# Reordering pooling sums, root batches and first loads in a hybrid attention layer on 8 cores

**Trace summary.** One profiled execution on the slowest core, in us unless ns is written; L12 is line 12 of the kernel. 1 busy time (PEld: TensorE's weight loads), 2 busy tenths in 40 slices (PEclk: granted clock), 3 DMA queues, 4 the chain that ended last, 5 costly groups with the idle time before them and its releaser, 6 DMA issues.

```text
span 838.4 us, 14303 instructions; the slowest of 8 cores (832.8 to 838.4 us)
## 1 busy us (share of the span) xinstructions
PE 744.6 (89%) x4740; PEld 409.4 (49%) x4740; DVE 466.5 (56%) x700; ACT 369.0 (44%) x628; POOL 262.8 (31%) x269
## 2 busy tenths in 40 slices
PE   0368999976579999999788999999999999999997
PEld 0224555544234444455547446555555555544443
DVE  3036852453746755654344578888888888311111
ACT  3047656863354444432544464555555555200000
POOL 2224500611001110024343633644444444223322
PEclk9999999986689999999899999999999999999999
DMA  9998863983953997629576960964443333313111
GB/s 189 153 243 260 164 89 51 143 108 41 158 111 53 132 121 104 68 23 192 138 101 124 177 102 7 147 86 54 52 52 56 50 45 49 54 50 89 75 65 61
DMA packets 92955, 84.66 MB, mean 101 GB/s; under 512 B 7378, under 2 KB 84050, under 8 KB 92884
## 3 DMA queue, kind: packets, MB, share of 16 engines
q0 software_dynamic: 79664, 68.76, 55.8%
q1 hardware_dynamic: 13220, 14.99, 5.7%
HBM read 128.89 MB, written 10.49 MB: 166 GB/s over the span
## 4 chain that ended last, share of the span: by engine, by line
PE 74%; DMA 12%; ACT 4%; issue 4%; DVE 3%; POOL 2%; POOLq 0%; DVEq 0%; ACTq 0%
PE ps L840 17%; PE ps L857 13%; PE ps L844 9%; PE ps L751 7%; DMA sb_xin<-xp 5%; PE ps L764 3%; DMA sb_xres_p<-xp 3%; PE ps L640 2%; DMA sb_ring<-w_mod 2%; DMA sb_ring<-w_np 2%; PE ps L730 2%; PE ps L615 2%; PE ps L629 2%; PE ps L715 2%; PE ps L777 2%
## 5 line engine op out<-in xcount | busy, mean ns | idle before, releaser
L1048 DVE SCALAR_TENSOR_TENSOR sb_tab<-ps,sb_cvec,sb_tab 128x510 f32<-128x510 f32 (+1 forms) x264 | 196.2, 748 | 30.9 <-ACT sb_tab L1032 11.4
L840 PE MATMUL ps<-sb_hT_p,sb_ring 128*128 128x512 bf16 x704 | 155.9, 379 | 0.8 <-DVE sb_tab L1048 0.8
L1032 ACT ACTIVATE sb_tab<-ps,sb_cvec 128x512 f32<-128x512 f32 x132 | 102.3, 778 | 94.6 <-PE ps L840 61.5
L500 POOL TENSOR_TENSOR sb_actT<-sb_tab 128x512 bf16<-128x512 f32 x66 | 83.9, 1272 | 135.9 <-ACT sb_tab L1013 135.9
L857 PE MATMUL ps<-sb_ring,sb_actT 128*128 128x512 bf16 x528 | 114.1, 379 | 0.0
L840 PEld LDWEIGHTS ps<-sb_hT_p,sb_ring 128*128 128x128 bf16 x704 | 68.6, 98 | 79.4 <-issue 1.3
L857 PEld LDWEIGHTS ps<-sb_ring,sb_actT 128*128 128x128 bf16 x528 | 51.7, 98 | 62.1
L844 PE MATMUL ps<-sb_hT_s,sb_ring 128*128 128x258 bf16 x704 | 81.0, 273 | 1.0 <-DVE sb_tab L1048 1.0
L844 PEld LDWEIGHTS ps<-sb_hT_s,sb_ring 128*128 128x128 bf16 x704 | 68.3, 97 | 14.7 <-issue 1.3
L960 ACT ACTIVATE sb_PT<-ps 128x514 bf16<-128x514 f32 (+1 forms) x72 | 44.3, 615 | 60.5 <-PE ps L715 60.1
L1040 DVE TENSOR_TENSOR sb_ybuf<-ps,sb_GF 128x512 f32<-128x512 f32 x24 | 16.6, 691 | 95.7 <-PE ps L857 95.7
(11 more groups left out here) (179 smaller groups left out, 1073.8 us busy)
## 6 DMA issues: line engine op xcount, KB each, us to landing
sb_ring<-w_mod POOLq DMA_DIRECT2D x12, 1024.0 KB, 19.2
sb_ring<-w_up POOLq DMA_DIRECT2D x22, 512.0 KB, 9.0
sb_ring<-w_in POOLq DMA_DIRECT2D x18, 512.0 KB, 13.1
sb_xres_p<-xp POOLq DMA_DIRECT2D x8, 512.0 KB, 17.9
sb_ring<-w_down POOLq DMA_DIRECT2D x4, 1024.0 KB, 9.5
yp<-sb_ybuf SPq DMA_DIRECT2D x16, 256.0 KB, 2.0
sb_ring<-w_in POOLq DMA_DIRECT2D x3, 1024.0 KB, 20.5
sb_xring<-xs POOLq DMA_DIRECT2D x6, 512.0 KB, 35.2
```

Source lines behind the costliest of these rows:

```text
L500: e.tensor_tensor(out=dst, in0=tab[:, s, 0, :], in1=tab[:, s, 1, :], op=ALU.mult).then_inc(*inc("act.T", k))
L840: i = e.matmul(ps[:, b, :], lhsT=r[:, kc, o0:o0 + 128], rhs=hT_p[:, kc, t * 512:(t + 1) * 512], start=kc == 0, stop=kc == 7)
L1032: e.activation(out=dst, in_=src, func=AF.Identity, scale=cvc[:, ch, 1:2], bias=cvc[:, ch, 3:4]).then_inc(*inc("cv.%s0" % nm, k))
L1048: return e.scalar_tensor_tensor(out=out, in0=a, scalar=s, in1=b, op0=op0, op1=op1)
```

**Starting point.**

| | us |
|---|---|
| median of 3 runs (839.76 to 841.74) | 840.05 |
| profiled execution, whole | 839.97 |
| profiled execution, span of the slowest core | 838.4 |
| PE busy in the span | 744.6 |

**Computes.**

```python
sa, ca, ga, sf, cf, gf = _modulation(cond, w_mod, b_mod)   # silu(cond) @ w_mod + b_mod
h = _rms(x, norm_mix_g) * (1 + ca) + sa
p, q, k, v, gp, gn = jnp.split(h @ w_in, IN_SPLITS, axis=-1)   # q, k: per-head RMS norm
na = attend(q, k, v)            # prompts: dense; grids: 8 x 16 window + 512 cached keys
pool = _pool_mixer(p, ...)      # 4 channel groups, centred means over 2, 4, 8, 16 tokens, minus the token
x = x + ga * ((sigmoid(gp) * (pool @ w_pool_proj) + sigmoid(gn) * (na @ w_na_proj)) @ w_o)
h = _rms(x, norm_ffn_g) * (1 + cf) + sf
x = x + gf * _conv_ffn(h, w_up, conv_w, conv_b, w_down)
```

**Patch.**

1. Start: modulation units and key halves are asked for in the order 0, 2, key half 0, 1, 3, key half 1. PE sums units 0 and 2 first, and 1 and 3 between the two halves of the first four key products; DVE makes the gain G1 in two halves of features. Tokens 8 to 13 are asked for by POOL behind its work on key chunk 0.
2. Pooling sums: all prompt groups, then all grid groups; two steps at each place instead of one (Q stage) or three (sample attention). X(0) moves behind B(0, 1), X(1) behind D(0, 1).
3. Q stage, j = 3: CK takes the bank of R and stands behind the projection PS; PS takes its two bank pairs in the other order; PV of turn (3, 2) stands ahead of the last PS. The first `eb_load` waits for the scores (2, 3) instead of (3, 3), and stands ahead of the gate weights; the second waits for (3, 3) and PV (3, 2).
4. Late stage: NQ is the square sum alone; the roots (NR) and normalized chunks (NX) come for chunks 0 to 3 together behind oc = 2 and 4 to 7 together behind oc = 6, for 12 and 8 to 11 one by one as before. T2 of chunks 0 to 3 moves behind oc = 3 and between WO 4 and 5.

The core of the diff:

```diff
-POOLS = [("p", 0), ("p", 1), ("p", 2), ("s", 0), ("s", 1), ("s", 2), ("p", 3), ("s", 3)]
+POOLS = [(kind, g) for kind in "ps" for g in range(4)]
...
             if j < 3:
                 out.append(("Q", (j + 1, b)))
-            else:
-                out.append(("CK", b))
...
+            if (j, b) == (3, 3):
+                out.append(("PV", done))
+                done = None
             if j == 3 or b % 2:
                 out.append(proj.pop(0))
+            if j == 3:
+                out.append(("CK", b))
...
-                out += chain[:1]
-                chain = chain[1:]
+                out += chain[:2]
+                chain = chain[2:]
...
-        out += chain[:3]
-        chain = chain[3:]
+        out += chain[:2]
+        chain = chain[2:]
...
+    R = lambda a, b: [("NR", (a, b))] + [("NX", k) for k in range(a, b + 1)]
...
+    out += S(2, "BD") + [("NQ", 3)] + S(2, "AC") + R(0, 3) + S(3, "BD") + [("U", "g11")] + S(3, "AC") + [("U", "pn1"), ("T2", (0, 0)), ("WO", 4), ("T2", (0, 1)), ("T2", (0, 2)), ("WO", 5), ("T2", (0, 3))]
...
+    out += S(6, "BDAC") + R(4, 7) + S(7, "BDAC") + [("T2", (1, i)) for i in range(4)] + [("U", "up1"), ("WO", 12), ("U", "up2"), ("WO", 8), ("NQ", 12)] + R(12, 12)
...
-    banks = Turns(mod=one(0, 1, 2, 3), t0=one(4, 5, 6, 7), main1=one(0, 1, 2, 3, 4), x5=one(5), tr=one(6, 7),
-                  Q=one(2, 1, 0), R=one(6), PP=one(3), PS=[(2, 3), (0, 1)], S=[(4, 5)], O1=one(7), O2=[(6, 7)],
+    banks = Turns(mod=one(0, 1, 4, 5), t0=one(4, 5, 6, 7), main1=one(0, 1, 2, 3, 4), x5=one(5), tr=one(6, 7),
+                  Q=one(2, 1, 0), R=one(6), PP=one(3), PS=[(0, 1), (2, 3)], S=[(4, 5)], O1=one(7), O2=[(6, 7)],
...
-        for u in (0, 1, 2, 3):
-            mod_unit(u, u)
...
         for half in range(2):
+            mod_unit(half, half)
+            mod_unit(2 + half, 2 + half)
             f = slice(4 * half, 4 * half + 4)
...
-        for c in range(4, 14):
+        for c in range(4, 8):
             x_load(c)
...
                 e.tensor_copy(out=h8(kb[:, c % 2, :]), in_=kfc(c)).then_inc(*inc("K.kb", c))
+                if c == 0:
+                    for c2 in range(8, 14):
+                        x_load(c2)
...
-                e.wait_ge(*(at("S.mm", (3, 3)) if t == 0 else at("PV.mm", (3, 3))))
+
+                e.wait_ge(*(at("S.mm", (2, 3)) if t == 0 else at("S.mm", (3, 3))))
+                if t:
+                    e.wait_ge(*at("PV.mm", (3, 2)))
...
                     for half in range(2):
+                        if c == 0 and half == 1:
+                            mod_feat(1, "mod")
+                            mod_feat(3, "mod")
...
-                b = take("Q", ("CK", k), ("ck.KT", k))
+                b = take("R", ("CK", k), ("ck.KT", k))
...
-            e.wait_ge(*at("n.sq", (2, c)))
-            rsqrt(st_n[0:m, c % 8:c % 8 + 1], st_n[0:m, c % 8:c % 8 + 1], eps1[0:m, :], "n2", c)
...
+            if step == "NR":
+                for c in range(k[0], k[1] + 1):
+                    e.wait_ge(*at("n.sq", (2, c)))
+                m = 2 if k[0] == 12 else 128
+                st = st_n[0:m, k[0] % 8:k[1] % 8 + 1]
+                rsqrt(st, st, eps1[0:m, :], "n2", k[1])
```

More of the change, by code:

```diff
@@ L186, in _late_plan @@
     S = lambda oc, names: [("S" + n, oc) for n in names]
[L187 to L190, removed]
+    R = lambda a, b: [("NR", (a, b))] + [("NX", k) for k in range(a, b + 1)]
+    out = S(0, "BDAC") + S(1, "BD") + [("U", "g10")] + S(1, "AC") + [("WO", 0), ("WO", 1)] + [("U", "res%d" % t) for t in range(4, 8)] + [("NQ", 0), ("WO", 2), ("NQ", 1), ("WO", 3), ("NQ", 2)]
+    out += S(2, "BD") + [("NQ", 3)] + S(2, "AC") + R(0, 3) + S(3, "BD") + [("U", "g11")] + S(3, "AC") + [("U", "pn1"), ("T2", (0, 0)), ("WO", 4), ("T2", (0, 1)), ("T2", (0, 2)), ("WO", 5), ("T2", (0, 3))]
+    out += S(4, "BD") + [("NQ", 4), ("WO", 6), ("NQ", 5)] + S(4, "AC") + [("WO", 7), ("NQ", 6)] + S(5, "BD") + [("U", "up0"), ("NQ", 7)] + [("U", "res%d" % t) for t in range(8, 12)] + S(5, "AC")
+    out += S(6, "BDAC") + R(4, 7) + S(7, "BDAC") + [("T2", (1, i)) for i in range(4)] + [("U", "up1"), ("WO", 12), ("U", "up2"), ("WO", 8), ("NQ", 12)] + R(12, 12)
+    for k in range(8, 12):
+        out += ([("WO", k + 1)] if k < 11 else []) + [("NQ", k)] + R(k, k)
     return out
@@ L435, in pool_engine @@
         mod_unit(9, 3)
+        eb_load(0, 0)
         g_unit("p", 0, 0, 1)
         g_unit("p", 0, 1, 3)
-        eb_load(0, 0)
         row_unit(0, 0, 4)
@@ L578, in pe_engine @@
         e.wait_ge(*at("init.scb"))
-        for u in (0, 1, 2):
+        for u in (0, 2):
             mod_feat(u, "mod")
@@ L582, in pe_engine @@
         for step, c in kv_plan:
-            if step == "MOD":
-                mod_feat(c, "mod")
-            elif step == "T":
+            if step == "T":
                 norm_tr(c[0], c[1], "t0" if c[0] == 0 else "tr")
@@ L885, in act_engine @@
                 cond = 0 if g < 2 else 1
-                e.wait_ge(*at("mod.G1"))
+                e.wait_ge(*at("mod.G1", i // 2 if g == 0 else 1))
                 e.wait_ge(*at("n.tr", c))
@@ L1125, in dve_engine @@
                 g, i = c
-                if not mods_done:
-                    for u in (0, 1, 2, 3):
-                        mod_add(u)
-                    mod_G("mod.G1", G1F, 8, 0, 3)
-                    e.wait_ge(*at("mod.G1"))
-                    mods_done = True
+                if g == 0 and i % 2 == 0:
+                    h = i // 2
+                    f = slice(4 * h, 4 * h + 4)
+                    mod_add(h)
+                    mod_add(2 + h)
+                    e.wait_ge(*at("mod.add", 2 + h))
+                    for cond in range(2):
+                        ts(G1F[:, cond, f], modF[:, cond, 8 + 4 * h:12 + 4 * h], 1.0, ALU.add).then_inc(*inc("mod.G1a", (h, cond)))
+                        e.wait_ge(*at("mod.G1a", (h, cond)))
+                        m = tt(G1F[:, cond, f], G1F[:, cond, f], cvec[:, f], ALU.mult)
+                    m.then_inc(*inc("mod.G1", h))
+                    e.wait_ge(*at("mod.G1", h))
                 if not hT_act(g, i):
@@ L1258, in norm2_x @@
             st = st_n[0:m, c % 8:c % 8 + 1]
-            e.wait_ge(*at("rs", ("n2", c)))
+            e.wait_ge(*at("rs", ("n2", 3 if c < 4 else 7 if c < 8 else c)))
             ts(out, x_ap, st, ALU.mult).then_inc(*inc("n.xh", (2, c)))
@@ L1276, in dve_engine @@
                 wo_ev(k, 2 if k == 12 else 128, 0 if k < 8 else 1)
-            elif step == "NQ":
+            elif step == "NX":
                 if k == 12:
```

7 lines of the change are left out of this document (3 added, 4 removed).

**Forecast.** PE was taken to bound the kernel, busy 89% of the span, with losses at the start, 180 to 252 and 400 to 464. Gains 0 + 9.4 + 10.8 + 9.8 = 30.0 took 839.97 to 810.0 us; range 802 to 826.

**Effect.** The kernel now needs 3.0% less time.

The changed kernel takes 814.27 us (median of 4 runs, 813.72 to 815.36) against 839.90 before (4 runs); the ratio is 0.970, 95% interval 0.967 to 0.972. It is faster by 25.6 us; 30.0 were forecast, and 814.3 lies within the range. The profiled execution took 814.08 us, its span is 812.5 on core 0; lines from L539 of the kernel before on stand 10 to 23 lines later now (L687 is L700, L742 is L755, L814 is L827).

The account below looks back on a forecast made before the run.

Parts of the forecast that it names:

- the account of DVE's queue: Q stage: DVE's work from 166.47 laid end to end, 37.3 us, ending at 203.8 with the last quarter's attention scaling.
- part 1: Start: new order of loads gains 0, between a loss of 2 and a gain of 1.5 us.
- part 2: Q stage: waits for cached-key evictions go, next stage begins at 205.5 instead of 214.9; gain 9.4, between 5.9 and 12.5.
- part 3: Start of the sample attention: the 8.64 us stall before the pooled projection goes; gain 10.8, between 8.6 and 13.4.
- the second bias: Sample attention: second bias piece, used 13 attention steps in, has some 25 us to land with 3 MB ahead.
- part 4: Late stage: earlier tanh and weight requests 8.0, no table load before chunk 7's tanh 1.8; gain 9.8, between 5 and 10.3.
- the upper end, 1.5: Start: greatest gain allowed, 1.5 us, with one 512 KB transfer less ahead of token chunks 4 to 7.
- The named cause: Q stage: PE waits about 2 us before the second to fourth sample projections for cached-key evictions, sharing banks 0 to 2.
- the warm end (23.8): Start of the sample attention: work up to the gate piece takes 23.8 us with a warm start (6.0 + 17.8).
- Half clock (815.7): Rival: half clock stays, Q stage gives 5.9 and start of sample attention 8.6; 815.7 us, chance 0.18.
- The late weights binding as before (817.0): Rival, late stage: transfers come no earlier, their queue not being empty, part 4 gives 2.8; 817.0 us, chance 0.08.
- The slower rival: Rival, Q stage: pairs of pooling steps paid in full, 3.0 us more a turn over eight turns; 851 us, chance 0.04.

Follow-up runs that it names:

- A: Changed kernel with the start undone: modulation units 0 to 3 ahead of both key halves, tokens 8 to 13 behind chunk 7; 815.2 us.
- E: Changed kernel with cached keys back ahead of the projection, old bank-pair order and value-product place, keeping the new bank of R; 819.7 us.
- F: Changed kernel with only the bank of the cached keys undone (shared with the queries again), their new place kept; 818.6 us.
- C: Changed kernel with old order and pace of the pooling sums and old places of the pooled projections; 819.3 us.
- L: K with one pooling step per turn throughout the Q stage and three per attention step; 809.4 us.
- I: Changed kernel with one pooling step per turn instead of two in the last quarter of the Q stage; 813.2 us.
- D: Changed kernel with the late stage undone: root of each chunk behind its square sum, transposes of chunks 0 to 3 in old places; 822.5 us.
- G: Changed kernel with the second half of the projection weights asked for ahead of the second half of the gate weights; 809.2 us.
- H: Changed kernel with the second bias table asked for ahead of gate weights 0,0 and 0,1; 815.0 us.
- K: Changed kernel with the edits of G, H and I together; 805.2 us, ratio 0.958 to the kernel before.

**Why the prediction was right, and where it was off.**

The forecast was 810.0, the result 814.3. Direction and places were right, and no rival took the place of a whole part. Sizes were off, two steps on transfers failed, and the account of DVE's queue did not hold. On the slowest cores the 4.1 us between the gains, 30.0 and 25.9 in the spans, are made of -0.5 (part 1), -1.6 (part 2), +1.4 (part 3), -1.3 (mostly the second bias), -2.4 (part 4) and +0.4 behind. The median of the eight spans fell by 28.5 us, from 835.8 to 807.2: a typical core gained nearly what was forecast, while the spans, 5.6 us apart before, are 10.4 apart after.

- **Part 1, 0.** Right only on the two slowest cores: -0.5, with the square of token chunk 7 at 64.08 before and 64.04 after and PE's first transposes of these chunks at 66.92 and 67.53. On the median of the eight cores this square begins at 64.8 before, 64.4 in A and 63.1 after, and the first query product at 127.1, 127.4 and 125.6. So chunk 7 landed sooner, by about as much as the upper end, 1.5, allowed; what released it isn't shown.
- **Part 2, 9.4.** It came to 7.8 on the profiled core, and on the eight cores the stage ended at 203.9 to 208.6, median 205.8, for 205.5. The steps to that number were less good. DVE's queue, laid end to end up to the attention scaling behind all 18 pooling steps, was to end at 203.8; that scaling ended at 208.76 (the row at 208.32). From 166.99 on DVE was busy for 34.07 of these 41.77 us: its work was less than the 37.3 summed, but it waited in between, longest 2.31 us for the last projection. So "end to end" failed; DVE was to be over 90% busy and was 85 and 84% (12.72 of 15, 20.18 of 24). PE's last attention product came at 206.38, for 202.4 at full clock: the last projection, behind the wait of 3.42 us, took 3.73 us for 2.00, in a stretch at clock 0.50. That 205.5, chosen between 202.4 and 209, lies at the median is in part luck, as the stage also began earlier on the median core. The named cause was only partly right. The prediction put three of the waits down to the banks shared with the cached keys; E and F show that the new place, with the pair order and the value product, is the larger part, 10.4 alone, and the bank 6.3 alone.
- **Part 3, 10.8.** Mis-sized low: 12.2 (24.96 us up to the gate piece where 26.4 were forecast). The clock was 0.95 over 204 to 230, closer to the warm end (23.8) than the sum took it. The stall's cause, the sums, is shown by C and L.
- **The second bias table.** It had 26.4 us, near the 25 that were said (27.6 from issue to use, less the wait of 1.16). The step that failed is that this would do: the table took 27.37 us to land, behind the gate weights. PE waited 1.16 us on core 0, and 6.57 in I, where the stage started earlier.
- **Part 4, 9.8.** 7.4 on the profiled cores, 8.2 by D. The issue of the weights came 8.4 us earlier against the end of the sample attention, just as worked out (417.08 - 371.44 = 45.64, 390.56 - 353.30 = 37.26). The step that failed is what followed: less than 1 us of waiting was forecast, 4.24 came, for 3.18 before, and 1.64 more for sixteen products at half clock (1.88 + 1.85 for 1.05 + 1.04). PE came to these weights 13.9 us after their issue, 13.5 before, so an earlier issue alone could not end the wait. They took 17.7 us to land, 16.3 before; G shows that their place in the queue is the cause, and without it the time is 5.1 lower. The table loads did go: five in this stage, nine before.
- **The rivals.** Half clock (815.7) is nearer to the result than the forecast is, but not in kind: its loss was to be in parts 2 and 3 alike, and part 3 was warm. The late weights binding as before (817.0) came true in part: they were asked for as early as forecast and still waited for. The slower rival priced a pair of steps at 3.0 us more a turn; C has 7.8 in eight turns, 1.0 a turn, because they overlap.

The rule on table switches (the Trainium skill, ScalarE: Activation LUTs, What ACT_TABLE_LOAD costs) would have made the sum 807. The row at 389.75 shows the tanh 0.01 us behind the end of its load, so no drain is seen here either, and the measured time lies on the other side of the forecast. The rule that the half rate is the default and activity releases it (the Trainium skill, TensorE: Matmul & The Clock Gate, Part 1) agrees with 202.29 and 411.47, where products right behind a wait of 3 to 4 us took nearly twice as long.

**What to carry to other kernels.**

When work is moved to an earlier stage, price it in both: here the pairs of sums cost 7.8 us of one stage to save 12.7 in the next, and the best size seems to lie between. When a stage is made shorter, list the transfers used inside it or at its end, and take their landing time from the trace under load, not from bytes; the first transfer needed belongs first in the queue, and edits that seem to give nothing alone (H, I) may only be covered by the next wait. With several cores, read a stage on all of them, since the slowest core of a run is the one with the worst sum of such waits.

**What was not expected of the hardware.**

The same 512 KB of projection weights landed 7.3 to 11.6 us after their issue where they stood ahead of the gate weights (G and K, all eight cores) and 11.9 to 20.6 behind them (after, H and I). Cores that run the same program differ in it: in one execution of the changed kernel it was 17.7 us on core 0 and 14.2 on core 3, and their spans are 812.5 and 802.1 us. By the timelines of PE these 10.4 us arise as 2.4 up to the first query product, 1.3 in the Q stage, 1.3 behind the first value product with the grid's own values (where core 0 waits for the bias table) and 5.5 in the late stage (129.1 and 123.6). In K the eight spans lie between 798.7 and 803.9.
